# Two-unit groups of products and a placement of the weight loads by release order, in an eight-core hybrid attention layer

## The chip, the cores and the metric

The program runs on the 8 cores of one Trainium2 chip. The metric is the device time of the slowest core in microseconds (us). No core waits for another: each computes its own piece of the output.

## What is computed

One decoder layer for 256 tokens of width 2048, in float32:

```
xn   = rmsnorm(x)
proj = xn @ w_in                      # latents, NSA q, 3 x (k, v), gates
y_mla = attention(16 heads, from the latents) @ w_proj_mla
y_nsa = (compressed + selected + window attention, 16 heads) @ w_proj_nsa
h    = x + (sig(g_mla) * y_mla + sig(g_nsa) * y_nsa) @ w_out
out  = h + (silu(rmsnorm(h) @ w_gate) * (rmsnorm(h) @ w_up)) @ w_down
```

With 256 tokens every weight is used once per core, so some 310 MB of weights stream through each core once.

## The kernel before

**Tiling.** Core n owns 64 tokens (n // 2) and one half of the output columns (n % 2). What all tokens need (keys, values, the compression branch) every core computes for all 256 tokens; everything else for its own 64. The products are cut into tiles (a range of weight columns, up to 512 wide, times the contraction), and a tile into units: usually two chunks of 128 rows. A unit of width 512 is 1024 columns, 512 KB; one of width 384 is 768 columns, 384 KB. There are 620 units, and each has its own DMA, before and after.

**Kinds of unit.** A wide unit (left side x or ckv, all 256 tokens) is split: ScalarE writes a high part into the buffer whi (split_hi, line 785; its copy is L783), VectorE writes the low part in place over the raw weights (split_lo, L1017), and TensorE makes three products of each (L1460, L1461, L1462), 12 matmuls a unit. A plain unit (own 64 tokens) goes to TensorE straight from the loaded weights in float32: L1470, 4 matmul records a unit. In the first stage I call a wide unit K and a plain one o.

**Order of the work.** schedule() (line 319) writes one list of units by hand, and every engine walks it. Phase 0 (units 0 to 203) is w_in: weave() (line 176) mixes 80 K and 124 o evenly, so that every K stands alone between one or two o, and 12 more o (COVER) follow. Phase 1 (line 470) weaves the attention pairs (per pair two wide units on ckv and two plain on cq) with 44 of the 54 units of the compression branch, and the last ten (TAIL) follow. Phase 2 is the two output projections with the NSA attention jobs between them, then w_out, the feed-forward gate and up, and the down product; all of these are plain units of 512 KB. Evictions, norms, transposes and attention steps are Steps that are put in the list at a position, "so many units after that unit" (add, empty, fill). The splits of a wide unit are issued up to AHEAD = 5 units ahead of its product; whi is a ring of 5 x 1024 columns.

**Where the loads go.** One loop on SyncE (lines 761 to 771) issues all loads in the order of the units, each behind one wait for the room that it writes to. A room of 1024 columns (4 KB a partition) is free again when the product of the unit in it is done. ring() (line 186) places the first part of the loads in raw, 8 rooms. Later, slots_later() (line 199) adds rooms where other tensors are dead (MORE_COLS, MORE_KB, line 78; more_room, line 540): 2 rooms at 48 KB after the last fk unit (position 277), 2 at 116 KB after the last ckv unit (286), 4 at 0 KB after the last MLA attention job, 3 at 16 KB after the second product of the value compression, 2 at 124 KB after its eviction. So it is 8 rooms up to position 277 and 21 at the end. SLOTS = 24 semaphores tell of landings. At position 20 (CONSTS_AT) the loop issues the six loads of constants; x itself comes in 8 pieces ahead of units 0, 2, ... 14. The step that splits and squares piece q stands in the list at position max(q - 1, 2q - 1 - AHEAD) (line 532); GpSimd's squares and sums of the pieces (L1327, L1328, L1331) end in the signal x_total.

**Memory that the change touches.** x_raw lies at 32 to 52 KB and is dead when x is split and summed (steps x_piece, signals x_lo and x_total); kT_n, the turned NSA keys, holds four groups in 16 KB from 32 KB on (line 658); xS and om at 72 KB (lines 665, 666); g_lat at 52 KB (line 656). TensorE waits in walk order: for the split (lo) or for the landing (loaded), then issues.

## Time and profile before

| what | us |
|---|---|
| median of three runs | 1034.57 (1029.6, 1034.57, 1065.58) |
| the profiled execution | 1030.7 |
| its span on the slowest core (core 3) | 1028.9 |
| spans of the 8 cores | 1022.8 to 1028.9 |
| TensorE busy | 885.5 |
| VectorE / ScalarE / GpSimd busy | 289.1 / 252.9 / 113.8 |
| moved by DMA | 314.12 MB, mean 305 GB/s |

The span runs from the first to the last instruction; 1.8 us of the execution lie around it. Busy TensorE is a model of pipelined matmuls: an engine that is "busy" 100% of a stretch had no gap, not necessarily its best pace. The DMA share is the mean busy share of the core's 16 DMA engines; GB/s is what they moved.

### The profile page before, as it was taken

How to read it: one execution, taken by the hardware profiler on the slowest of the kernel's cores; microseconds unless marked ns; L12 is line 12 of the kernel's file. 1: busy time of each engine (PE TensorE's matmuls, PEld its weight loads, DVE VectorE, ACT ScalarE, POOL GpSimd, SP SyncE). 2: the span in 40 equal slices, each digit the busy share in tenths (PEclk: the TensorE clock that was granted, in tenths of full speed). 3: DMA queues.
4: the chain of work that ended last, by engine and by line, in shares of the span. 5: the costliest groups of instructions: out<-in, count | busy, mean ns of one | idle time of the engine just before them, and what ended most of it. 6: DMA issues, size and time to landing. Idle time of an engine off the chain costs nothing.

```text
span 1028.9 us, 10997 instructions; the slowest of 8 cores (1022.8 to 1028.9 us)
## 1 busy us (share of the span) xinstructions
PE 885.5 (86%) x4110; PEld 411.7 (40%) x4110; DVE 289.1 (28%) x556; ACT 252.9 (25%) x559; POOL 113.8 (11%) x207
## 2 busy tenths in 40 slices
PE   5879999999999989999999999776767767677676
PEld 3546566666665455565544443111111111111111
DVE  5533354343223224455443321211111111111000
ACT  4323233433323233444323221110000000000000
POOL 6700001410000403132200000000000000000000
PEclk9989999999999999999999999999999999999999
DMA  8898899999999998888999999999999999999996
GB/s 263 252 290 275 275 288 267 302 314 318 319 312 326 286 303 258 258 281 260 308 340 313 344 285 333 317 344 321 329 328 319 336 327 332 324 335 322 331 331 248
DMA packets 91664, 314.12 MB, mean 305 GB/s; under 512 B 10335, under 2 KB 10591, under 8 KB 91547
## 3 DMA queue, kind: packets, MB, share of 16 engines
q1 hardware_dynamic: 91531, 312.89, 94.6%
q10 hardware_dynamic: 80, 0.52, 0.2%
q8 instruction: 33, 0.54, 0.2%
q14 instruction: 20, 0.16, 0.1%
HBM read 313.11 MB, written 0.26 MB: 305 GB/s over the span
## 4 chain that ended last, share of the span: by engine, by line
PE 55%; DMA 41%; DVE 1%; ACT 1%; issue 0%; SPq 0%; DVEq 0%; ACTq 0%
DMA more_raw<-w_half 24%; PE ps L1470 23%; DMA raw<-w_half 11%; PE ps L1460 9%; PE ps L1462 7%; PE ps L1461 7%; DMA raw<-w_shared 6%; PE ps L1575 4%; PE ps L1442 3%; PE ps L1610 2%; DVE wlo L1017 1%; ACT whi L783 1%; PE ps L1518 0%; PE ps L1465 0%; SPq L771 0%
## 5 line engine op out<-in xcount | busy, mean ns | idle before, releaser
L1017 DVE TENSOR_TENSOR wlo<-raw,whi 128x1024 fp32r<-128x1024 f32 (+2 forms) x95 | 107.6, 1133 | 214.5 <-ACT whi L783 214.3
L1470 PE MATMUL ps<-more_raw,hS 128*64 128x512 f32 x432 | 121.5, 647 | 53.0 <-DMA more_raw<-w_half 52.4
L783 ACT ACTIVATE whi<-raw 128x1024 fp32r<-128x1024 f32 (+2 forms) x95 | 91.2, 960 | 212.4 <-DMA raw<-w_shared 198.8
L1470 PE MATMUL ps<-raw,xS 128*64 128x512 f32 (+2 forms) x544 | 124.5, 567 | 14.4 <-DVE xT_lo L1033 11.1
L1460 PE MATMUL ps<-whi,xT_hi 128*128 128x384 f32 (+2 forms) x320 | 126.3, 395 | 5.8 <-DVE wlo L1017 5.8
L1462 PE MATMUL ps<-whi,xT_lo 128*128 128x384 f32 (+2 forms) x320 | 117.8, 368 | 0.0
L1461 PE MATMUL ps<-wlo,xT_hi 128*128 128x384 f32 (+2 forms) x320 | 117.7, 368 | 0.0
L783 ACT ACTIVATE tmp<-ps 64x512 f32<-64x512 f32 (+2 forms) x71 | 33.3, 469 | 282.4 <-PE ps L1470 282.0
L1470 PE MATMUL ps<-raw,hS 128*64 128x512 f32 x272 | 73.2, 616 | 30.2 <-DMA raw<-w_half 29.7
L1460 PEld LDWEIGHTS ps<-whi,xT_hi 128*128 128x128 f32 x320 | 61.1, 191 | 68.0 <-issue 42.1
L1470 PEld LDWEIGHTS ps<-more_raw,hS 128*64 128x64 f32 x432 | 23.4, 140 | 146.2 <-DMA more_raw<-w_half 124.2
L1462 PEld LDWEIGHTS ps<-whi,xT_lo 128*128 128x128 f32 x320 | 61.2, 191 | 6.6
L1461 PEld LDWEIGHTS ps<-wlo,xT_hi 128*128 128x128 f32 x320 | 61.4, 192 | 5.1
L1470 PEld LDWEIGHTS ps<-raw,xS 128*64 128x64 f32 x544 | 31.4, 137 | 63.7 <-issue 46.5
L1470 PEld LDWEIGHTS ps<-raw,hS 128*64 128x64 f32 x272 | 13.9, 134 | 85.7 <-DMA raw<-w_half 72.1
L1460 PE MATMUL ps<-whi,ckvT_hi 128*128 128x256 f32 x128 | 38.7, 303 | 5.1 <-DVE wlo L1017 2.9
L1470 PE MATMUL ps<-more_raw,fS 128*64 128x512 f32 x112 | 32.1, 658 | 11.1 <-DMA more_raw<-w_half 10.9
L1284 DVE TENSOR_TENSOR tmp<-ps,tmp 64x512 f32<-64x512 f32 x11 | 7.5, 683 | 120.9 <-ACT tmp L783 120.9
L1277 DVE TENSOR_TENSOR ff_g<-ps,tmp 64x512 f32<-64x512 f32 x11 | 7.5, 683 | 118.2 <-ACT tmp L783 118.2
L1470 PE MATMUL ps<-raw,fk 128*60 128x512 f32 (+1 forms) x192 | 38.2, 504 | 1.2 <-DMA raw<-w_shared 1.2
L1462 PE MATMUL ps<-whi,ckvT_lo 128*128 128x256 f32 x128 | 37.1, 290 | 0.0
L1461 PE MATMUL ps<-wlo,ckvT_hi 128*128 128x256 f32 x120 | 34.9, 291 | 0.0
(236 smaller groups left out, 912.8 us busy)
## 6 DMA issues: line engine op xcount, KB each, us to landing
raw<-w_shared SPq DMA_DIRECT2D x195, 512.0 KB, 6.8
more_raw<-w_half SPq DMA_DIRECT2D x155, 512.0 KB, 19.1
raw<-w_half SPq DMA_DIRECT2D x96, 512.0 KB, 19.3
raw<-w_shared SPq DMA_DIRECT2D x112, 384.0 KB, 6.2
more_raw<-w_shared SPq DMA_DIRECT2D x41, 512.0 KB, 10.1
raw<-w_shared SPq DMA_DIRECT2D x8, 448.0 KB, 6.2
raw<-w_shared SPq DMA_DIRECT2D x8, 432.0 KB, 5.8
x_raw<-xT SPq DMA_DIRECT2D x8, 320.0 KB, 10.8
```

The costliest lines, as they stand in the source:

```text
L783: return nc.scalar.activation(dst, src, ACT.Copy, **kw)
L1017: nc.vector.tensor_tensor(raw_of(u, wlo), raw_of(u, raw), hi_of(u).bitcast(F32), ALU.subtract).then_inc(sem["lo"], 1)
L1277: nc.vector.tensor_tensor(ff_g[:, s["n"] % 2, :], ps[s["tile"].banks[0]][TOP, :], tmp[TOP, s["tmp"], :], ALU.add).then_inc(sem["free_dve"], 1)
L1284: nc.vector.tensor_tensor(u, ps[s["tile"].banks[0]][TOP, :], u, ALU.add)
L1442: return nc.tensor.transpose(dst, src, ident[0:rows, 0:rows])
L1460: nc.tensor.matmul(dst, x_hi, w_hi, start=first and not (shared and t), stop=False, skip_group_check=shared)
L1461: nc.tensor.matmul(dst, x_hi, w_lo, start=False, stop=False, skip_group_check=shared)
L1462: ins = nc.tensor.matmul(dst, x_lo, w_hi, start=False, stop=last, skip_group_check=shared)
L1470: ins = nc.tensor.matmul(dst, x, w_hi, start=c0 + c < 2, stop=c0 + c >= tile.chunks - 2, skip_group_check=True)
L1575: return nc.tensor.matmul(dst, l, r, skip_group_check=True, **kw)
L1610: return nc.tensor.matmul(dst, l, r, skip_group_check=True, **kw)
```

## The change

Five things. (1) The list of phase 0 (woven as oo, KK, oo, KK, oo, oo, KK, ...), from position 10 on, is woven of groups of two units of one kind (KK, oo) in place of single ones; the first 4 K and 6 o (EARLY) stay as they were. In phase 1 the compression units go in twos, and the two cq units of a pair stand together. (2) Loads stay one per unit (LOAD_UNITS = 1), but SyncE waits only if the room's last unit is later than one that it has waited for. (3) places() replaces ring() and slots_later(): for each load in order it looks over all rooms, in cells of 128 columns, for the stretch whose last holder is released first. (4) More rooms: 2 at 72 KB from the start; 3 at 44 KB once x is split and summed; 3 at 32 KB after the last scores; all 5 rooms of whi after the last ckv unit; and the 2 + 2 at 116 KB and 4 + 3 at 0 KB as before. The 2 at 48 KB go. That is 10 rooms from the start, 13 after x, 32 at the end. To make place, kT_n holds three groups of keys (KEYS = 3), and the fourth group's keys wait for the scores of the first; xS and om move to 68 KB, g_lat to 112 KB, g_query to 116 KB. (5) AHEAD = 6, SLOTS = 40.

```diff
-MORE_COLS = (2 * UNIT, 2 * UNIT, 4 * UNIT, 3 * UNIT, 2 * UNIT)
-MORE_KB = (48, 116, 0, 16, 124)
-SLOTS = 24
-AHEAD = 5
+CELL = 128
+KEYS = 3
+ROOM_KB = (None, 72, 32, 0, 116)
+LOAD_UNITS = 1
+EARLY = (4, 6)
+SLOTS = 40
+AHEAD = 6
...
-def slots_later(units, places, more):
-    start = more[0][0]
-    out = {u: (0, places[u][0], places[u][1] and (places[u][1], "used")) for u in units if u.pos <= start}
-    free = list(more)
-    for k in range(RAW_COLS // UNIT):
-        u = max((u for u in out if out[u][1] < (k + 1) * UNIT and out[u][1] + size(u) > k * UNIT), key=lambda u: u.pos)
-        free.append((u.pos, 0, k * UNIT, u, "used"))
-    for u in units[len(out):]:
-        slot = min(free, key=lambda f: f[0])
-        free.remove(slot)
-        out[u] = (slot[1], slot[2], slot[3:])
-        free.append((u.pos, *slot[1:3], u, "used"))
+def in_groups(units, n=2):
+    return [units[k:k + n] for k in range(0, len(units), n)]
+def joined(groups):
+    return [u for g in groups for u in g]
+class Load:
+    def __init__(self, n, units):
+        self.n, self.units, self.pos = n, units, units[0].pos
+        self.about = {"tile": units[0]["tile"], "chunk": units[0]["chunk"], "m": sum(u["m"] for u in units)}
+    def __getitem__(self, name):
+        return self.about[name]
+def loads_of(units):
+    out = []
+    for n, u in enumerate(units):
+        v = out[-1][-1] if out else None
+        if v and len(out[-1]) < LOAD_UNITS and v["tile"] is u["tile"] and v["chunk"] + v["m"] == u["chunk"] and n > sum(EARLY) and not u["alone"]:
+            out[-1].append(u)
+        else:
+            out.append([u])
+    return [Load(n, us) for n, us in enumerate(out)]
+def places(loads, rooms):
+    cells = [[[pos, None, first] for cols, pos, first in room for _ in range(cols // CELL)] for room in rooms]
+    out, seen, latest = {}, set(), -1
+    for load in loads:
+        n, best = -(-size(load) // CELL), None
+        for k, row in enumerate(cells):
+            for c in range(len(row) - n + 1):
+                free = max(cell[0] for cell in row[c:c + n])
+                edge = (c > 0 and row[c - 1][0] == row[c][0]) + (c + n < len(row) and row[c + n][0] == row[c + n - 1][0])
+                if best is None or (free, edge) < best[:2]:
+                    best = (free, edge, k, c)
+        free, _, k, c = best
+        assert free < load.pos, (free, load.pos)
+        took = cells[k][c:c + n]
+        waits = [w for cell in took for w in cell[2] if cell[1] is None and w not in seen]
+        waits = list(dict.fromkeys(waits))
+        seen.update(waits)
+        held = [cell[1] for cell in took if cell[1] is not None]
+        if held:
+            u = max(held, key=lambda u: u.pos)
+            if u.pos > latest:
+                waits.append((u, "used"))
+                latest = u.pos
+        if load.n >= SLOTS:
+            assert loads[load.n - SLOTS].units[-1].pos <= latest, load.n
+        out[load] = (k, c * CELL, waits)
+        for cell in took:
+            cell[0], cell[1] = load.units[-1].pos, load.units[-1]
...
-        more = [(delays.get(step, step.pos), k + 1, c, step, signal)
-                for k, (cols, step, signal) in enumerate(self.more_room) for c in range(0, cols, UNIT)]
-        self.raw_place = slots_later(units, ring(units, RAW_COLS), more)
+        self.loads = loads_of(units)
+        rooms = [[(cols, max([-1] + [delays.get(step, step.pos) for step, _ in first]), first) for cols, *first in room] for room in self.rooms]
+        self.load_place = places(self.loads, rooms)
+        self.raw_place = {}
+        for load in self.loads:
+            k, c, _ = self.load_place[load]
+            for u in load.units:
+                self.raw_place[u] = (k, c)
+                u.about["load"], u.about["opens"] = load, u is load.units[0]
+                c += size(u)
...
-    phase0 = weave(kv_units, own_units[:-COVER]) + own_units[-COVER:]
+    (kv0, own0), n0 = EARLY, len(own_units) - COVER
+    phase0 = weave(kv_units[:kv0], own_units[:own0])
+    phase0 += joined(weave(in_groups(kv_units[kv0:]), in_groups(own_units[own0:n0]))) + own_units[n0:]
...
-        mla += uk.units + uv.units + uq.units
+        mla += [uk.units, uv.units, uq.units]
...
-    phase1 = weave(mla, cmp_units[:-TAIL]) + cmp_units[-TAIL:]
+    phase1 = joined(weave(mla, in_groups(cmp_units[:-TAIL]))) + cmp_units[-TAIL:]
...
+            old = jobs[PAIRS + 2 * (g - KEYS) + 1] if g >= KEYS else None
+            kn_turns[g] = [sc.fill(start, max(d + 2 * br - 2, 2 * br), "turn_kn", ("act", "dve")[br], g=g, br=br, of=k_norms[g], old=old) for br in range(2)]
...
-    sc.more_room = list(zip(MORE_COLS, (fk_last, mla_uk_last, jobs[PAIRS - 1]["values"], w2v.last, cmp_v), ("used", "used", "valued", "used", "free_dve")))
+    x_done = [(x_steps[-1], "x_lo"), (x_steps[-1], "x_total")]
+    sc.rooms = [
+        [(RAW_COLS,)],
+        [(2 * UNIT,)],
+        [(3 * UNIT, (jobs[-1]["scores"], "scored")), (3 * UNIT, *x_done)],
+        [(4 * UNIT, (jobs[PAIRS - 1]["values"], "valued")), (3 * UNIT, (w2v.last, "used"))],
+        [(2 * UNIT, (mla_uk_last, "used")), (2 * UNIT, (cmp_v, "free_dve"))],
+        [(HI_COLS, (mla_uk_last, "used"))],
+    ]
...
+                for step, signal in sc.load_place[load][2]:
                     sp.wait_ge(sem[signal], step.at[signal])
-                src = A["w_half" if mine else "w_shared"][off:off + P * size(u)].rearrange("(p n) -> p n", p=P)
-                sp.dma_start(raw_of(u, raw), src).then_inc(loaded[u.pos % SLOTS], 16)
+                src = A["w_half" if mine else "w_shared"][off:off + P * size(load)].rearrange("(p n) -> p n", p=P)
+                sp.dma_start(load_dst(load), src).then_inc(loaded[load.n % SLOTS], 16)
...
+                    if s["old"]:
+                        act.wait_ge(sem["scored"], s.past(s["old"]["scores"], "scored"))
+                    copy(kT_n[:, s["g"] % KEYS, :, s["br"], :], fill_keys(s)).then_inc(sem["fill_act"], 1)
```

## Rows read from the trace of the kernel before

**Rows 1.** Page, the chain that ended last, by engine

```profile
PE 55%; DMA 41%; DVE 1%; ACT 1%; issue 0%; SPq 0%; DVEq 0%; ACTq 0%
```

**Rows 2.** Windows by stage, all engines, core 3

```profile
core 3: us, PE busy (x) PEld busy (x) DVE busy (x) ACT busy (x) POOL busy (x), PEclk, DMA share, GB/s
0.00:60.00 60.00, 38.96 (x156) 23.01 (x157) 29.77 (x31) 22.16 (x45) 37.41 (x39) 0.96 0.90 266
60.00:200.00 140.00, 140.00 (x654) 90.82 (x653) 57.48 (x117) 49.70 (x82) 13.50 (x28) 0.98 0.92 278
200.00:340.00 140.00, 139.46 (x652) 85.73 (x650) 46.45 (x56) 48.90 (x82) 14.29 (x28) 1.00 1.00 318
340.00:390.00 50.00, 42.62 (x234) 24.29 (x233) 13.43 (x22) 15.48 (x36) 15.63 (x20) 0.96 0.94 295
390.00:490.00 100.00, 99.49 (x622) 60.15 (x622) 50.16 (x119) 41.83 (x118) 24.97 (x71) 0.99 0.82 262
490.00:600.00 110.00, 109.15 (x559) 52.04 (x559) 42.73 (x129) 35.14 (x113) 7.43 (x23) 1.00 0.98 320
...
650.00:1000.00 350.00, 246.30 (x930) 51.53 (x928) 38.27 (x62) 29.82 (x59) 0.55 (x1) 0.97 1.00 328
```

**Rows 3.** DMA issues of the page: KB each, median us from issue to landing

```profile
raw<-w_shared SPq DMA_DIRECT2D x195, 512.0 KB, 6.8
more_raw<-w_half SPq DMA_DIRECT2D x155, 512.0 KB, 19.1
```

**Rows 4.** SyncE's own waits, 390 to 490 us: us in total, times, longest

```profile
SPq L771 <- PE ps L1470: 50.4, 39, 4.3
SPq L771 <- PE ps L1462: 33.6, 11, 6.2
```

**Rows 5.** SyncE's own waits, 540 to 600 us

```profile
SPq L771 <- PE ps L1470: 46.1, 24, 3.4
```

**Rows 6.** Groups of the page: busy us, mean ns of one, idle before

```profile
L1470 PE MATMUL ps<-raw,xS 128*64 128x512 f32 (+2 forms) x544 | 124.5, 567 | 14.4 <-DVE xT_lo L1033 11.1
L1460 PE MATMUL ps<-whi,xT_hi 128*128 128x384 f32 (+2 forms) x320 | 126.3, 395 | 5.8 <-DVE wlo L1017 5.8
```

**Rows 7.** Chain in order of time near 230 us: start us, us, what

```profile
228.28 1.87 PE ps L1470 x8
230.14 0.37 PE ps L1460
230.51 0.17 PE ps L1461
...
232.42 1.01 PE ps L1470 x4
```

**Rows 8.** SyncE's timeline at the start: start us, us, what it issues

```profile
23.78 14.37 SPq L771 DMA_DIRECT2D raw<-w_shared  x6
38.19 0.92 SPq L764 DMA_DIRECT2D tables<-tables  x1
...
41.77 28.02 SPq L771 DMA_DIRECT2D raw<-w_shared  x14
```

**Rows 9.** GpSimd's timeline, the last squares and sums of x

```profile
43.72 3.15 POOL L1331 TENSOR_TENSOR x_sq<-x_sq 128x384 f32<-128x384 f32 x2
```

**Rows 10.** DMA queues, 20 to 42 us

```profile
DMA packets 2469, 7.02 MB, mean 319 GB/s; under 512 B 276, under 2 KB 322, under 8 KB 2468
```

**Rows 11.** DMA queues, 42 to 56 us

```profile
DMA packets 973, 2.75 MB, mean 197 GB/s; under 512 B 112, under 2 KB 322, under 8 KB 973
```

**Rows 12.** TensorE's timeline: start us, us, what, idle before and its releaser

```profile
55.48 1.54 PE L1470 MATMUL ps<-raw,xS 128*64 128x384 f32 x4 [3.28 <-DMA raw<-w_shared]
59.40 0.80 PE L1460 MATMUL ps<-whi,xT_hi 128*128 128x512 f32 x1 [2.38 <-DVE wlo L1017]
...
360.99 1.07 PE L1470 MATMUL ps<-raw,fk 128*60 128x512 f32 x4 [1.17 <-DMA raw<-w_shared]
364.92 0.36 PE L1460 MATMUL ps<-whi,ckvT_hi 128*128 128x256 f32 x1 [2.86 <-DVE wlo L1017]
```

More of the change, by code:

```diff
@@ L164, in __init__ @@
         starts = list(range(0, chunks - singles, per_unit)) + list(range(chunks - singles, chunks)) + [chunks]
-        self.units = [Step("unit", ("used",) if plain else ("hi", "lo", "used"), tile=self, chunk=c, m=c1 - c, first=c == 0, last=c1 == chunks)
+        self.units = [Step("unit", ("used",) if plain else ("hi", "lo", "used"), tile=self, chunk=c, m=c1 - c, first=c == 0, last=c1 == chunks, alone=c1 - c < per_unit)
                       for c, c1 in zip(starts, starts[1:])]
@@ L494, in schedule @@
         if p % 2 == 0:
-            kn_turns[g] = [sc.fill(start, max(d + 2 * br - 2, 2 * br), "turn_kn", ("act", "dve")[br], g=g, br=br, of=k_norms[g]) for br in range(2)]
+            old = jobs[PAIRS + 2 * (g - KEYS) + 1] if g >= KEYS else None
+            kn_turns[g] = [sc.fill(start, max(d + 2 * br - 2, 2 * br), "turn_kn", ("act", "dve")[br], g=g, br=br, of=k_norms[g], old=old) for br in range(2)]
         q = sc.fill(start, d + NSA_AT - 2, "turn_q", "act", which="nsa", p=p, of=nsa_q_norm, old=jobs[-1])
@@ L548, in transfers @@
     out, offset = [], {False: 0, True: 0}
-    for u in sc.units:
-        mine = u.pos >= sc.first_half_unit
-        out.append((u, mine, offset[mine]))
-        offset[mine] += P * size(u)
+    for load in sc.loads:
+        mine = load.pos >= sc.first_half_unit
+        out.append((load, mine, offset[mine]))
+        offset[mine] += P * size(load)
     return out, offset[False], offset[True]
@@ L648, in build @@
         qT = over("qT", [HALF, 2, P], F32, 31)
-        more_raw = [over(f"more_raw{k}", [P, n], F32, kb) for k, (n, kb) in enumerate(zip(MORE_COLS, MORE_KB))]
-        more_wlo = [over(f"more_wlo{k}", [P, n], F32R, kb) for k, (n, kb) in enumerate(zip(MORE_COLS, MORE_KB))]
-        raw, wlo = [raw_ring, *more_raw], [wlo_ring, *more_wlo]
+        rooms = [(k, sum(part[0] for part in room), ROOM_KB[k]) for k, room in enumerate(sc.rooms[:-1]) if k]
+        raw = [raw_ring] + [over(f"more_raw{k}", [P, n], F32, kb) for k, n, kb in rooms] + [whi_raw]
+        wlo = [wlo_ring] + [over(f"more_wlo{k}", [P, n], F32R, kb) for k, n, kb in rooms] + [whi_wlo]
         x_raw = over("x_raw", [P, KD, TOKENS], F32, 32)
@@ L655, in build @@
         lat_q = over("lat_q", [OWN, RANK], F32, 36)
-        g_lat = over("g_lat", [P, 2, RANK], F32, 52)
+        g_lat = over("g_lat", [P, 2, RANK], F32, 112)
         fk = over("fk", [P, FK_CHUNKS, CROWS], F32, 32)
-        kT_n = over("kT_n", [HALF, 2, GROUPS, 2, SEQ], F32, 32)
+        kT_n = over("kT_n", [HALF, KEYS, 2, 2, SEQ], F32, 32)
         kc_in = over("kc_in", [P, TT, GROUPS, 2 * P], F32, 56)
@@ L758, in _ @@
             sp.dma_start(gcols[:], A["gcols"]).then_inc(gcols_in, 16)
[L759 to L768 removed]
+            for load, mine, off in LOADS:
+                for u in load.units:
+                    if u.pos % 2 == 0 and u.pos < 2 * X_PIECES:
+                        x_piece(u.pos // 2)
+                    if u.pos == CONSTS_AT:
+                        for dst, src in consts:
+                            sp.dma_start(dst, src).then_inc(const_in, 16)
+                for step, signal in sc.load_place[load][2]:
                     sp.wait_ge(sem[signal], step.at[signal])
[L770 to L771 removed]
+                src = A["w_half" if mine else "w_shared"][off:off + P * size(load)].rearrange("(p n) -> p n", p=P)
+                sp.dma_start(load_dst(load), src).then_inc(loaded[load.n % SLOTS], 16)
             for s in sc.walk("sp"):
@@ L1215, in _ @@
                     dve.wait_ge(sem["filled"], s.past(s, "filled"))
-                    nc.vector.tensor_copy(kT_n[:, :, s["g"], s["br"], :], fill_keys(s)).then_inc(sem["fill_dve"], 1)
+                    if s["old"]:
+                        dve.wait_ge(sem["scored"], s.past(s["old"]["scores"], "scored"))
+                    nc.vector.tensor_copy(kT_n[:, s["g"] % KEYS, :, s["br"], :], fill_keys(s)).then_inc(sem["fill_dve"], 1)
                 elif k == "scores":
@@ L1583, in _ @@
                             mm(SC, qT[:, c, :], kcT[:, c, :], start=False, stop=c == 1)
-                            ins = mm(S[:, :], qT[:, c, :], kT_n[:, c, g, :, :].rearrange("p b n -> p (b n)"), start=False, stop=c == 1)
+                            ins = mm(S[:, :], qT[:, c, :], kT_n[:, g % KEYS, c, :, :].rearrange("p b n -> p (b n)"), start=False, stop=c == 1)
                     else:
```

30 lines of the change are left out of this document (14 added, 16 removed).

## The prediction

> **What bounds the kernel now.** I read the chain first: TensorE 55%, DMA 41% of the span [rows 1]. An average of this kind hides stages, so the windows by stage come next [rows 2]. The reader is to see two kernels in them. Up to about 600 us TensorE has no gap to speak of, and the DMA engines are busy only 0.90, 0.92, 1.00, 0.94, 0.82 and 0.98 of the stages. From 650 us on TensorE is busy 246.3 of 350 us and the DMA share is 1.00 at 328 GB/s: the weights alone set the pace, and the end. So a microsecond is won only where the DMA engines stop idling before that. The idle time is (1 - share) x length: 6.0 us in 0 to 60, 11.2 in 60 to 200, 0 in 200 to 340, 3.0 in 340 to 390, 18.0 in 390 to 490, 2.2 in 490 to 600, about 40 in all. What stops the DMA is room: SyncE waits 84 of 100 us in 390 to 490 for products to free one [rows 4], and 46.1 of 60 us late in phase 2 [rows 5]. A load is then 6.8 us from issue to landing, against 19.1 us when the queue is deep [rows 3].
>
> I sum against the profiled execution (1030.7 us; span 1028.9 and 1.8 around it). The median of the runs shown, 1034.57, lies 0.4% above it, and the lowest run, 1029.6, 0.1% below. 2% is about what a measurement can tell from no change: that is 1010.1 against the profiled execution.
>
> **(a) Groups of two in phase 0.** From a plain run to a wide one and back TensorE loses time. Two o take 1.87 us of the chain, one takes 1.01: so 0.86 each and 0.15 on entering. The first matmul of a K takes 0.37 against 0.17 us: 0.20 on entering [rows 7]. A pair of switches costs 0.35 us. L1460 has 320 records of phase 0, 80 K at 4 each; L1470 has 544, 136 o [rows 6]. Before, each of the 80 K is a run of its own. After, the first 4 stay single and 76 make 38 runs: 42, so 38 pairs fewer, 13.3 us of TensorE. In phase 1 the wide units still stand alone between the pairs of compression units, so there the switches stay; I take 0 (bounds -1 for a step now late by a unit, +1 for an adjacent pair).
>
> The DMA must follow. From 60 to 340 us its need is 280 - 11.2 = 268.8 us, TensorE's after the change 280 - 13.3 = 266.7. So this stage gives 11.2, not 13.3: it becomes bound by the DMA. The lower bound is half of 13.3, 6.7, if the idle 11.2 us, all before 200 us, can't be carried as a lead into 200 to 340, where the share is 1.00 already.
>
> **(b) The stop of SyncE at load 17.** This is where I differ from the plain reading of the change. The loop issues in order, so one wait for a room holds everything behind it. I placed the first loads with the rule of places(): K takes 8 cells, o takes 6, and the order is o K o K o o K o K o, then oo KK oo KK oo. Loads 0 to 10 fill the 10 rooms of the start. Load 11 goes where unit 0 lay, 12 to unit 1's, 13 to 3's, 14 to 2's, 15 to 4's, 16 to 6's. For load 17 (a K, 8 cells) the stretch with the least planned release is the new room at 44 KB, planned for position 7 (2 x 7 - 1 - AHEAD), against 8 for that of units 7 and 8. Its real release is x_total, the end of GpSimd's sums at 43.72 + 3.15 = 46.87 us [rows 9]. GpSimd works on x without a pause from some 10 us on, so earlier pieces of x don't help. Now compare: before, the last of six loads (units 14 to 19) goes at 38, the constants follow from 38.19, load 20 goes at 41.77 [rows 8]. After, load 17 goes at 46.9, with three loads at some 0.45 us the constants start at 48.3, and load 20 goes at 51.8: 10.0 us later. The DMA was full up to 42 us (319 GB/s) [rows 10]; loads 17 to 19 are 1.3 MB of that, 4.1 us, so now it runs dry at about 38 and idles 9 us. The constants then take their slow stretch as before (197 GB/s over 14 us) [rows 11]. Unit 20 was late already: TensorE waited 3.28 us for it at 55.48 and 2.38 at the K behind it [rows 12]. Now it lands about 10 us later. So the start costs 9 to 10 us of both engines; I take -9.5. Bounds: 0 (if the transfers ahead are slower than I think and still fill the queue), -12 (if TensorE's clock falls to its lower level twice).
>
> (a) and (b) together: 11.2 - 9.5 = 1.7, taken as 2 at 340 us.
>
> **(c) 340 to 390 us.** Twelve plain units in a row outrun 8 rooms: TensorE waits 1.17 and 2.86 us [rows 12]. More rooms would cover this if they were full, but by (a) the DMA has no lead at 340. It can use its 3.0 idle us: 0 to 4.0, taken 2.
>
> **(d) Rooms in phase 1.** 13 rooms in place of 8 up to position 277. Five rooms are 5 x 0.524 MB = 2.62 MB, at 328 GB/s 8.0 us, and the stage has 18.0 idle us, of which they can take 8.0. TensorE sets the pace here, so the rest stays idle. Bounds 5 (leftover cells: a room of 16 cells holds two o, not 2.7) to 8; taken 8.
>
> **(e) The five rooms of whi and the others.** They come at position 286, about 490 us. Another 8.0 us of loads would fit, but from 490 us on only 2.2 us and some 1 us around 600 are idle. Bounds 0 to 3.2, taken 3. The three rooms of the old keys come when the DMA idles no longer: 0. The longer queue after 650 us gives nothing, since the share is 1.00.
>
> **What the other edits cost.** KEYS = 3: ScalarE and VectorE wait for the scores of pair 1, planned some 13 positions before; behind them stand evictions of two banks; cover enough, 0 (if gone, one score late, 2 us). AHEAD = 6 with a whi of five rooms moves splits by a unit: 0 to 1. Moved xS, om, g_lat: no instruction. Fewer waits on SyncE: it is not the bound, 0.
>
> **Sum.** 2 + 2 + 8 + 3 = 15 us off: 1030.7 - 15 = 1015.7, say 1016.
>
> One rule of the Trainium skill speaks to the rate in these stages. The row first: with all eight cores streaming and the share at 1.00 a core gets 328 GB/s, and in the stage with share 0.82 it gets 262, which is 320 per full share [rows 2]. HBM Reference, section Specifications (TRN2), says that the two cores of a pair share some 716 GB/s, about 358 each, and that one alone gets more. By this, idle time of one core is the other's bandwidth, and filling it lengthens every transfer. Going by the rows, the per-share rate doesn't rise when both idle more, and the sum stands; going by the rule, the fourth rival below would have its cause.
>
> **Rivals.**
> *No stop at the start.* The queue stays fed over the wait for x_total, or the load that meets it comes later than my hand placement says. Then (a) counts in full: 11 + 2 + 8 + 3 = 24, 1007. For it: my placement is, and (b) rests on one row. Against: the room is planned for position 7 and is real at 46.87 us; one of these early loads must meet it.
> *Every cover holds.* As this, and the waits at 55 and 361 us go too: 13.3 + 4 + 8 + 3.2 + 4 = 32.5, 998. Against: DMA full at 200 to 340.
> *The lead is never built.* The stop costs 12, (a) gives only its 6.7, (c) 0, (d) 5, (e) 2: 1.7 off, 1029. For it: the share of 1.00 in 200 to 340.
> *The streams get in each other's way (slower).* Place: 60 to 490 us, where now all cores would stream almost without idle time. Price: each 1% off the full-share rate is 4.3 us over these 430 us. It eats the 15 us at 3.5%; at 5% it costs 21.5 us, and the result is 1015.7 + 21.5 = 1037. For it: the rate per full share is 302 GB/s in 60 to 200 (278 / 0.92) and 318 in 200 to 340, below 328. Against: those stages have shorter rows (384 KB units), and 390 to 490, with 512 KB units, has 320 at 0.82.
>
> **How the numbers follow.** Forecast 1016: 0.50, own range 1010 to 1022. No stop: 0.22. Every cover: 0.06. No lead: 0.17. Slower: 0.05. Faster by over 2% are the second and third and a tenth of the first: 0.22 + 0.06 + 0.05 = 0.33. Slower by over 2% (1051) needs a rate 8% down: 0.03, and 0.64 is within 2%. The range for 8 in 10 leaves out the last case, most of the every-cover case and the end of the no-lead case: 1002 to 1028.
>
> **What would show it.** (b): SyncE's timeline has a gap before a load at 46.9 us, the constants start near 48 and not at 38.19, TensorE's wait near 55 us moves to about 65. (a): near 230 us the chain shows L1470 and 24 matmuls of K in turn, and last wide product of phase 0 ends some 2 to 4 us earlier than before. (c): smaller waits near 361 us. (d): SyncE's waits in phase 1 stay, the share rises from 0.82. (e): share 1.00 from 490 us on. After that the same 328 GB/s to the end. I am wrong if the constants are issued at 38 us, if the share in 60 to 200 stays at 0.92, or if the rate at full share falls.

## The result, and the profile after

| | before | after |
|---|---|---|
| median, us | 1033.03 | 1018.68 |
| runs, us | 1029.6 to 1065.58 | 1017.15 to 1019.75 (four) |
| the profiled execution, us | 1030.7 | 1017.15 |
| its span on the slowest core | 1028.9 (core 3) | 1015.3 (core 5) |

The runs of before are the three shown above and one more, 1031.48. The ratio is 0.9871, 95% interval 0.9836 to 0.9906; it leaves out the execution at 1065.58 us, which was in the chip's slower state. The gain is 14.4 us by the medians of all runs, 13.3 by the ratio, 13.5 by the two profiled executions. The forecast was 1016, 14.7 under the profiled execution; the range was 1002 to 1028. In this code the helper lines have moved: L1470 is now L1552 (plain products), L1460, L1461 and L1462 are L1542, L1543 and L1544 (wide products), L771 is L844 for SyncE's waits for a signal and L846 for its waits for a product and its loads.

Windows by stage of the changed kernel, columns as in [rows 2]:

```profile
core 5: us, PE busy (x) PEld busy (x) DVE busy (x) ACT busy (x) POOL busy (x), PEclk, DMA share, GB/s
0.00:60.00 60.00, 39.55 (x150) 24.27 (x150) 28.66 (x29) 21.31 (x44) 35.61 (x38) 0.91 0.76 217
60.00:200.00 140.00, 131.48 (x632) 89.95 (x632) 58.65 (x120) 49.43 (x82) 13.66 (x22) 0.95 0.95 297
200.00:340.00 140.00, 135.86 (x662) 91.08 (x660) 45.63 (x55) 49.70 (x82) 17.38 (x33) 0.99 0.98 319
340.00:390.00 50.00, 46.29 (x253) 25.88 (x252) 13.72 (x22) 15.49 (x36) 16.85 (x23) 0.97 0.95 311
390.00:490.00 100.00, 99.53 (x642) 61.24 (x641) 54.17 (x125) 42.07 (x121) 23.72 (x68) 1.00 0.86 287
490.00:600.00 110.00, 108.48 (x552) 51.26 (x553) 39.98 (x126) 35.95 (x117) 7.25 (x23) 1.00 0.99 320
...
650.00:1000.00 350.00, 245.90 (x950) 50.70 (x948) 36.80 (x58) 29.72 (x59) 0.55 (x1) 1.00 1.00 331
```

The reader is to see two things. The first stage moves less than before, 217 GB/s against 266 [rows 2]: a loss. From 60 to 490 us each stage moves more (by 1 GB/s only in 200 to 340), above all 287 against 262 in 390 to 490. The last stage is the same stream, 331 against 328 GB/s.

SyncE's timeline at the start, to set beside [rows 8]:

```profile
22.15 4.95 SPq L846 DMA_DIRECT2D raw<-w_shared  x3
46.07 0.33 SPq L846 DMA_DIRECT2D more_raw<-w_shared  x1
46.44 0.90 SPq L846 DMA_DIRECT2D raw<-w_shared  x2
47.38 0.43 SPq L841 DMA_DIRECT2D tables<-tables  x1
...
51.93 1.11 SPq L846 DMA_DIRECT2D more_raw<-w_shared  x2
```

SyncE's own waits, 0 to 60 us (us in total, times, longest):

```profile
SPq L844 <- POOL x_sq L1413: 18.9, 1, 18.9
```

The DMA queues, 20 to 47 us in 40 slices (busy tenths, then GB/s):

```profile
DMA  9899989999999899999999730000010000000000
GB/s 288 277 335 363 335 292 386 322 355 333 322 343 312 302 394 302 290 290 367 351 326 367 275 140 36 0 0 0 0 24 0 0 0 0 0 0 0 0 0 0
DMA packets 1805, 5.22 MB, mean 193 GB/s; under 512 B 208, under 2 KB 208, under 8 KB 1804
```

Load 17 goes at 46.07 us, and the DMA engines stand empty from about 37 us until then. What it does to TensorE is in its timeline (idle before and its releaser in brackets), beside [rows 12]:

```profile
66.73 2.83 PE L1552 MATMUL ps<-more_raw,xS 128*64 128x384 f32 x8 [8.24 <-DMA more_raw<-w_shared]
71.34 0.79 PE L1542 MATMUL ps<-whi,xT_hi 128*128 128x512 f32 x1 [1.78 <-DVE wlo L1096]
71.93 0.63 PE L1543 MATMUL ps<-wlo,xT_hi 128*128 128x512 f32 x1
...
75.58 0.40 PE L1543 MATMUL ps<-wlo,xT_hi 128*128 128x512 f32 x1
```

One wide matmul takes 0.63 us right after the wait and 0.40 four microseconds later. The granted clock of 60 to 200 us is 0.95, against 0.98 before, 4.2 us of the 140, part of which lies in the wait itself. So the wait costs a second time, by the clock.

The chain near 230 us, to set beside [rows 7]:

```profile
229.47 1.87 PE ps L1552 x8
231.34 0.37 PE ps L1542
231.71 0.17 PE ps L1543
...
235.70 3.58 PE ps L1552 x16
239.28 0.37 PE ps L1542
```

A wide run now lasts 235.70 - 231.34 = 4.36 us for 24 matmuls, where two single ones, at 0.37 and eleven times 0.173 (that is 3.99 / 23), took 4.55. Four plain units take 3.58, where two pairs took 3.74. Each pair of switches still costs 0.35.

Where the time came from, unit by unit (when unit n had landed and when TensorE had used it, changed kernel minus kernel before, in the two profiled executions, us): unit 29: +10.1 and +10.0; unit 100: -0.3 and +5.7; unit 203, the end of the woven part of phase 0: +1.2 and +5.3; unit 240: -3.9 and -1.8; unit 276: -8.7 and -4.9; unit 384, in w_out: -11.6 and -2.7; the last: -13.5 and -13.5. So up to some 350 us TensorE is later than before, and the gain is made behind that.

### The profile page after: what moved, and what is told of

It is laid out like the page before. It is cut to its first block, busy times and chain, and to the rows that moved or that the text cites. A ratio compares the mean times of both kernels' runs of the same rounds, so it can differ in the third digit from the quotient of the medians.

```text
span 1015.3 us, 11001 instructions; the slowest of 8 cores (1007.2 to 1015.3 us)
## 1 busy us (share of the span) xinstructions
PE 865.8 (85%) x4110; PEld 415.6 (41%) x4110; DVE 289.4 (29%) x556; ACT 251.4 (25%) x559; POOL 115.0 (11%) x207
## 4 chain that ended last, share of the span: by engine, by line
PE 54%; DMA 39%; POOLq 2%; POOL 1%; issue 1%; DVE 1%; SPq 1%; ACT 1%; DVEq 0%
PE ps L1552 23%; DMA more_raw<-w_half 19%; DMA whi_raw<-w_half 8%; PE ps L1542 7%; DMA raw<-w_half 7%; PE ps L1543 7%; PE ps L1544 7%; DMA raw<-w_shared 5%; PE ps L1658 4%; PE ps L1524 3%; POOLq L1382 2%; PE ps L1693 2%; POOL x_sq L1413 1%; POOL x_sq L1410 0%; SPq L841 0%
## 5 line engine op out<-in xcount | busy, mean ns | idle before, releaser
L1552 PE MATMUL ps<-more_raw,hS 128*64 128x512 f32 x432 | 117.1, 620 | 49.8 <-DMA more_raw<-w_half 49.1
L1542 PE MATMUL ps<-whi,xT_hi 128*128 128x384 f32 (+2 forms) x320 | 124.0, 387 | 7.6 <-DVE wlo L1096 6.7
L1544 PE MATMUL ps<-whi,xT_lo 128*128 128x384 f32 (+2 forms) x320 | 119.0, 372 | 0.0
L1096 DVE TENSOR_TENSOR wlo<-raw,whi 128x1024 fp32r<-128x1024 f32 (+2 forms) x68 | 77.0, 1137 | 109.6 <-ACT whi L858 109.5
L858 ACT ACTIVATE whi<-raw 128x1024 fp32r<-128x1024 f32 (+2 forms) x68 | 64.7, 954 | 110.1 <-DMA raw<-w_shared 106.1
L1543 PE MATMUL ps<-wlo,xT_hi 128*128 128x384 f32 (+2 forms) x232 | 86.8, 374 | 0.0
L1552 PE MATMUL ps<-raw,xS 128*64 128x384 f32 (+2 forms) x328 | 72.1, 556 | 13.6 <-DVE xT_lo L1112 13.6
L1542 PEld LDWEIGHTS ps<-whi,xT_hi 128*128 128x128 f32 x320 | 62.0, 194 | 45.1 <-issue 22.3
L1552 PEld LDWEIGHTS ps<-more_raw,hS 128*64 128x64 f32 x432 | 22.2, 135 | 140.7 <-DMA more_raw<-w_half 118.3
L1544 PEld LDWEIGHTS ps<-whi,xT_lo 128*128 128x128 f32 x320 | 62.0, 194 | 6.8
L1552 PE MATMUL ps<-more_raw,xS 128*64 128x512 f32 (+2 forms) x216 | 50.8, 579 | 9.9 <-DMA more_raw<-w_shared 8.2
L1552 PE MATMUL ps<-raw,hS 128*64 128x512 f32 x152 | 41.0, 617 | 17.4 <-DMA raw<-w_half 17.2
L1096 DVE TENSOR_TENSOR more_wlo<-more_raw,whi 128x1024 fp32r<-128x1024 f32 (+2 forms) x28 | 31.5, 1125 | 59.4 <-ACT whi L858 59.2
L1552 PE MATMUL ps<-whi_raw,hS 128*64 128x512 f32 x120 | 33.2, 631 | 16.7 <-DMA whi_raw<-w_half 16.6
L1543 PEld LDWEIGHTS ps<-wlo,xT_hi 128*128 128x128 f32 x232 | 45.6, 197 | 4.2
L1552 PE MATMUL ps<-more_raw,fS 128*64 128x512 f32 x106 | 29.1, 615 | 13.2 <-DMA more_raw<-w_half 12.7
L1552 PEld LDWEIGHTS ps<-raw,xS 128*64 128x64 f32 x328 | 20.8, 138 | 46.6 <-issue 31.7
L858 ACT ACTIVATE whi<-more_raw 128x1024 fp32r<-128x1024 f32 (+2 forms) x28 | 27.4, 980 | 47.0 <-DMA more_raw<-w_shared 44.6
L1542 PE MATMUL ps<-whi,ckvT_hi 128*128 128x256 f32 x128 | 37.4, 292 | 0.4 <-DVE wlo L1096 0.4
```

Source lines behind the costliest of these rows:

```text
L858: return nc.scalar.activation(dst, src, ACT.Copy, **kw)
L1096: nc.vector.tensor_tensor(raw_of(u, wlo), raw_of(u, raw), hi_of(u).bitcast(F32), ALU.subtract).then_inc(sem["lo"], 1)
L1542: nc.tensor.matmul(dst, x_hi, w_hi, start=first and not (shared and t), stop=False, skip_group_check=shared)
L1543: nc.tensor.matmul(dst, x_hi, w_lo, start=False, stop=False, skip_group_check=shared)
L1544: ins = nc.tensor.matmul(dst, x_lo, w_hi, start=False, stop=last, skip_group_check=shared)
L1552: ins = nc.tensor.matmul(dst, x, w_hi, start=c0 + c < 2, stop=c0 + c >= tile.chunks - 2, skip_group_check=True)
```

## The experiments

Ten edited kernels and, twice, the changed kernel itself ran on three chips. The kernel before had medians of 1023.46, 1042.83 and 1031.72 us there, so only times of one chip are compared directly. On the first two chips some pairs of cores spend a stage of some 160 us at a granted clock of 0.81; in the kernel before such cores are 22 to 23 us longer. To compare in spite of it I take the mean span of all cores whose mean granted clock is 0.976 or more (the *undisturbed cores*), less the same mean of the kernel before on the same chip; cores with one such stage (mean clock 0.954 to 0.97) are compared with such cores of the kernel before. The kernel before has 1016.9, 1017.2 and 1024.8 us on its undisturbed cores on the three chips. Below, "by cores" means this difference. Where two such differences from different chips are subtracted, the result rests on the kernel before being a fair yardstick for each; the changed kernel, at -13.6 on one chip and -12.9 on another, says that it holds to about 1 us there. The first chip has no run of the changed kernel.

My theory: the stop at load 17 costs some 10 us, groups give some 11, the early rooms 8, those of whi up to 3. The rivals are that the stop is hidden, that the groups give nothing by themselves, and that the gain is due to the rooms alone.

**The changed kernel again.** No edit; on the second chip and on the third.

> The changed kernel itself, beside the others on one chip. All theories: ratio to before 0.984 to 0.991, load 17 goes out at some 46 us behind the wait for the sums of x.

1046.3 us median (1027.85 to 1087.8) beside 1042.83; too many executions hold the low stage for a ratio. By cores -13.6 (24 of its core runs).

> The changed kernel itself once more, as the measure for the three others on this chip. Ratio 0.983 to 0.991 of the kernel before; SyncE stops at load 17 until about 46 us; on cores whose mean granted clock is at least 0.97, a span 4 to 14 us under that of the kernel before.

1018.51 us (1016.95 to 1021.49) beside 1031.72, ratio 0.9877 [0.9857, 0.9896]; by cores -12.9. So the gain was measured three times: 13.3 us by the ratio of the result, then 13.6 and 12.9 by cores.

**No stop.** The three rooms at 44 KB are planned for when the sums of squares are used, and no early load meets them.

```diff
-    x_done = [(x_steps[-1], "x_lo"), (x_steps[-1], "x_total")]
+    x_done = [(x_steps[-1], "x_lo"), (x_steps[-1], "x_total"), (sc.x_sums, "x_summed")]
```

> The changed kernel, but the room at 44 KB is planned with the step that really frees it (the sums of x, position 16), so a later load meets it. Theory (the stop at load 17 costs both engines about 10 us, and the stage up to 340 us has no slack to give them back): no wait of SyncE on the sums before the constants, constants issued near 38 us, the first K after unit 203 some 8 us earlier than in the changed kernel, the end 8 us earlier, ratio to before about 0.979. Rival (the idle DMA time of 60 to 200 us had absorbed the stop already: by unit 100 the changed kernel's loads land when those of before do): the end moves by 0 to 3 us, ratio about 0.986.

On the first chip: 1015.47 us (1015.02 to 1035.31), ratio 0.9925 [0.9907, 0.9942]. SyncE's timeline:

```profile
22.23 9.74 SPq L846 DMA_DIRECT2D raw<-w_shared  x6
32.01 0.78 SPq L841 DMA_DIRECT2D tables<-tables  x1
```

The stop is gone: the constants go at 32.01 us, 6.2 earlier than before the change, since the new rooms already serve here. In phase 0 this is what was hoped for, with unit 203 used 13.5 us earlier than in the profile of before and unit 240 18.2. Then it is given back, and the windows show where (core 3):

```profile
60.00:200.00 140.00, 140.00 (x694) 96.86 (x692) 60.32 (x122) 51.07 (x88) 22.04 (x38) 1.00 0.95 302
200.00:340.00 140.00, 138.68 (x683) 90.19 (x682) 46.39 (x58) 51.90 (x84) 18.48 (x24) 1.00 1.00 331
340.00:390.00 50.00, 50.00 (x261) 28.34 (x258) 19.39 (x39) 16.11 (x48) 14.64 (x32) 0.82 0.94 313
390.00:490.00 100.00, 99.53 (x560) 60.73 (x560) 45.30 (x105) 36.65 (x110) 20.41 (x61) 0.81 0.70 230
```

From 342 to 502 us TensorE has hardly a gap and a granted clock of 0.81; a slower TensorE frees rooms later, and the DMA share falls to 0.70. All eight cores of this execution show it, and 30 of the 32 core runs have a mean clock that says the same (28 of one such stage, 2 of two). By cores with one stage the kernel is at -27.8 (28 core runs against 4 of before), by the two undisturbed ones at -29.3. So the stop costs 14 to 16 us against the changed kernel's -13 and -13.6 on the other chips, and the median shows only part of it, because the low stage, rare in the kernel before on this chip, is the rule here.

**Rooms without groups.** Both lists woven of single units, as before; the stop stays.

```diff
-    phase0 = weave(kv_units[:kv0], own_units[:own0])
-    phase0 += joined(weave(in_groups(kv_units[kv0:]), in_groups(own_units[own0:n0]))) + own_units[n0:]
+    phase0 = weave(kv_units, own_units[:n0]) + own_units[n0:]
...
-    phase1 = joined(weave(mla, in_groups(cmp_units[:-TAIL]))) + cmp_units[-TAIL:]
+    phase1 = weave(joined(mla), cmp_units[:-TAIL]) + cmp_units[-TAIL:]
```

> The changed kernel with the lists of phase 0 and 1 woven of single units as before; rooms, placement and the stop stay. Theory (38 pairs of switches at 0.35 us are 13 us of TensorE, of which the DMA lets some 8 through by unit 203, and less by the end, since after the stop the DMA is as late as TensorE): 5 us slower than the changed kernel, ratio to before about 0.991. Rival (the stage is bound by the DMA, so switches cost nothing): the same as the changed kernel, 0.987. Other rival (the order in twos does harm by its bursts): faster than the changed kernel.

1041.2 us median (1023.5 to 1100.49); ratio 1.0008 [0.9985, 1.0031]; by cores +2.2 (32 against 52; the 8 cores with one low stage, against 4, are at -1.8). Parts two to five of the change without the first are worth nothing. In this order the stop comes at load 19 and not 17: SyncE issues it at 45.28 us, the constants follow at 45.66, and TensorE's longest wait behind it is 5.76 us.

**Groups without rooms.** The kernel before with the two lists of the changed one: 8 rooms, SLOTS = 24, AHEAD = 5, no stop.

```diff
...
-    phase0 = weave(kv_units, own_units[:-COVER]) + own_units[-COVER:]
+    kv0, own0, n0 = 4, 6, len(own_units) - COVER
+    phase0 = weave(kv_units[:kv0], own_units[:own0])
+    phase0 += joined(weave(in_groups(kv_units[kv0:]), in_groups(own_units[own0:n0]))) + own_units[n0:]
...
-    phase1 = weave(mla, cmp_units[:-TAIL]) + cmp_units[-TAIL:]
+    phase1 = joined(weave(mla, in_groups(cmp_units[:-TAIL]))) + cmp_units[-TAIL:]
```

> The kernel of before with the lists woven in twos alone: 8 rooms up to position 277, 21 at the end, no stop at load 17. Theory: TensorE saves up to 13 us by unit 203, but four o in a row outrun 8 rooms, so some 8 are left; nothing is added later; ratio about 0.992, end 8 us earlier. Rival (with 8 rooms the bursts starve TensorE, also of its clock): 0.998 to 1.005.

1040.9 us (1021.14 to 1062.28), no ratio; by cores +0.4 (30 against 52), by the 6 with one low stage -4.4 against 4. The groups alone are worth nothing that these runs can show either, where 8 us was expected.

**Neither the stop nor groups.** The edits of the first and of the second experiment together.

> No stop at load 17 (room at 44 KB planned with the real end of the sums of x) and the lists woven of single units: rooms alone, without the stop. Theory (switches are worth their 0.35 us only where the DMA can follow; without the stop it can): unit 203 is used 8 to 13 us later than in the kernel with groups and without the stop; TensorE then waits less often for nothing and keeps its clock or not. If the granted clock falls to 0.81 in phase 1 here too, the fall does not come from the groups but from the gapless stage. Ratio 0.985 to 0.992. Rival (groups are worth nothing): unit 203 within 3 us of the kernel with groups.

1031.02 us (1030.14 to 1032.94), ratio 0.9892 [0.9875, 0.991]; by undisturbed cores -10.4, by cores with one low stage -11.7. Against rooms without groups (on the first chip) this puts the stop at 12.6; against no stop with groups it puts the groups at 16 to 19.

**Groups with 8 rooms in phase 0.** As no stop, but the rooms at 44 KB and 72 KB come only after the last fk unit.

```diff
-    x_done = [(x_steps[-1], "x_lo"), (x_steps[-1], "x_total")]
+    x_done = [(x_steps[-1], "x_lo"), (x_steps[-1], "x_total"), (fk_last, "used")]
...
-        [(2 * UNIT,)],
+        [(2 * UNIT, (fk_last, "used"))],
```

> The changed kernel with its five early rooms (72 and 44 KB) given only from the last fk unit on: 8 rooms up to there, 32 at the end, no stop at load 17. Theory: the early rooms carry the 8 us of phase 1 and the lead that phase 0 needs for the groups; against the changed kernel unit 29 is 10 us earlier, units 240 to 301 some 8 us later, and the end 3 to 8 us later: ratio 0.990 to 0.996. Rival (the rooms at the end decide, and the early ones only brought the stop): as fast as the changed kernel or faster, 0.987 or below.

1040.8 us (1031.8 to 1081.7), ratio 0.9946 [0.9893, 0.9999] on this chip, yet by undisturbed cores +8.3 (66 against 46; spans of 1011.6 to 1038.2, a wide spread) and by the 10 cores with one low stage +0.1. The ratio differs in sign because every execution of the kernel before has the low stage on some core of this chip, and half of the ten of this kernel have none. So the total is settled only as far as this: no gain, by either kind of core. The stage is clear in the profile (core 5):

```profile
60.00:200.00 140.00, 134.37 (x656) 91.80 (x654) 56.83 (x118) 48.49 (x83) 12.18 (x27) 0.99 0.91 278
200.00:340.00 140.00, 123.44 (x576) 84.18 (x576) 39.75 (x50) 43.13 (x75) 14.25 (x24) 0.93 0.84 274
```

With 8 rooms and groups TensorE idles 16.6 us of 200 to 340 and the DMA share is 0.84: both wait for each other. Before, with single units, it was 139.46 busy and 1.00 [rows 2].

**Groups with 11 rooms.** As no stop, with the 2 rooms at 72 KB late.

```diff
-        [(2 * UNIT,)],
+        [(2 * UNIT, (fk_last, "used"))],
```

> Without the stop, and the two rooms at 72 KB come only after the last fk unit: 8 rooms from the start and 11 after x in phase 0. If groups of two need depth (they gained some 16 us with 10 and 13 rooms and lost with 8), 11 rooms should keep most of it: 2 to 6 us slower than with 13, so 1017 to 1022 where that version had 1015.5 against 1023. If it is only the early lead that counts and 11 rooms are as good as 13 from 60 us on: within 2 us of it. If it is slower than the kernel before (over 1025), then groups are worth something only with all the rooms.

1021.36 us (1019.82 to 1022.27), ratio 0.9899 [0.9884, 0.9914]; by cores -9.6. That is 18 us behind no stop with all rooms (-27.8, first chip), and 14 behind the kernel of this chip that has all rooms but no groups in phase 1 (-23.9, below), where I had expected 2 to 6. Neither is the same kernel on the same chip but for the two rooms. The windows (core 6):

```profile
60.00:200.00 140.00, 138.79 (x688) 96.04 (x688) 58.78 (x120) 50.91 (x87) 19.44 (x38) 1.00 0.94 290
200.00:340.00 140.00, 130.33 (x622) 86.74 (x618) 43.12 (x53) 47.47 (x77) 9.29 (x17) 0.98 0.96 306
```

TensorE in 200 to 340: 123.44 us busy with 8 rooms, 130.33 with 11, 138.68 with 13. Groups need depth, and with 13 rooms TensorE idles 1.3 us; no run had more.

**Without the rooms of whi.**

```diff
-        self.load_place = places(self.loads, rooms)
+        self.load_place = places(self.loads, rooms[:-1])
```

> The changed kernel without the five rooms of whi (27 rooms at the end in place of 32). Theory: the DMA has only some 3 us of idle time from 490 us on that these rooms can fill, so 3 us slower than the changed kernel, ratio about 0.990. Rival (a room is worth its transfer, 1.6 us each): 8 us slower, 0.995.

1036.01 us (1020.98 to 1095.72), ratio 1.005 [0.9952, 1.0149]; by cores -4.2 (22 against 52). Against the changed kernel's -12.9 and -13.6 these rooms are worth some 9 us, nearly three times my upper bound of 3.2; the 5 cores with one low stage say 6 (-8.0 against -13.8). The stage where they are missing:

```profile
490.00:600.00 110.00, 108.49 (x546) 49.99 (x542) 40.24 (x126) 34.33 (x109) 5.75 (x16) 1.00 0.93 299
```

The share is 0.93 and not 0.99, 6.6 us of idle DMA, with TensorE just as busy. Unit 384 has landed 5.2 us earlier than in the profile of before, and 11.6 with these rooms. The lead built before 490 us has to lie somewhere while TensorE, the slower one up to 600 us, catches up.

**Constants spread.** As no stop, with one constant ahead of each of loads 15 to 20 in place of six ahead of load 20.

```diff
-                    if u.pos == CONSTS_AT:
-                        for dst, src in consts:
-                            sp.dma_start(dst, src).then_inc(const_in, 16)
+                    if 0 <= u.pos - CONSTS_AT + 5 < len(consts):
+                        dst, src = consts[u.pos - CONSTS_AT + 5]
+                        sp.dma_start(dst, src).then_inc(const_in, 16)
```

> No stop at load 17, and the six loads of constants go out one each ahead of loads 15 to 20 in place of all six ahead of load 20. Theory: the DMA rate of 20 to 60 us rises, load 20 lands 2 to 4 us earlier than with the constants in one block, but the end moves by less than 3 us, since in phase 1 TensorE's granted clock is what is short (0.81 if the stage before has no gaps). Rival: the gain of 2 to 4 us reaches the end.

1036.71 us (1036.06 to 1076.54) beside 1042.83, no ratio. None of the 48 core runs was undisturbed; by cores with one low stage -26.1, against -27.8 without the edit. It gains nothing that these runs can show.

**Phase 1 of single units.** As no stop, with groups in phase 0 alone.

```diff
-    phase1 = joined(weave(mla, in_groups(cmp_units[:-TAIL]))) + cmp_units[-TAIL:]
+    phase1 = weave(joined(mla), cmp_units[:-TAIL]) + cmp_units[-TAIL:]
```

> Without the stop (room at x planned with the sum of the squares), groups of two in phase 0 only; phase 1 woven of single compression units as before the change. Theory A (the stage of granted clock 0.81 after 340 us comes because TensorE has no gap any more from 60 us on): the clock still falls to 0.8 somewhere between 340 and 600 us on most cores, time 1013 to 1020 at a kernel before of 1023 to 1033. Theory B (the new order of phase 1 draws it): no such stage, time 1000 to 1008. In phase 1 itself the groups were put at nothing, so without the clock the time should not differ from that of the groups by over 2 us.

1006.31 us (1005.54 to 1007.38), ratio 0.9756 [0.9741, 0.977]; by cores -23.9. This is the fastest version, 12 us under the changed kernel beside it (11 by cores). By cores it lies 4 behind no stop with both kinds of groups (-27.8), so the groups of phase 1, which the prediction had at nothing, may be worth some 4 us where the clock stays high; that compares two chips. None of its 32 core runs has a low stage (core 6):

```profile
200.00:340.00 140.00, 137.86 (x678) 89.94 (x678) 45.27 (x56) 50.21 (x81) 15.46 (x23) 1.00 1.00 327
340.00:390.00 50.00, 46.28 (x267) 25.83 (x264) 18.10 (x36) 18.73 (x51) 14.63 (x31) 0.97 1.00 329
390.00:490.00 100.00, 100.00 (x634) 60.39 (x634) 50.35 (x122) 40.01 (x119) 24.14 (x68) 1.00 0.84 265
490.00:600.00 110.00, 109.12 (x544) 49.32 (x542) 36.94 (x116) 33.61 (x104) 2.85 (x10) 1.00 1.00 325
```

**A run of 4 plain units.** As no stop, with COVER = 4 in place of 12.

```diff
-COVER = 12
+COVER = 4
```

> Without the stop, and only 4 in place of 12 plain units stand in a row at the end of phase 0; the other 8 are mixed into it. Theory A (TensorE without a gap draws the low granted clock): still a stage at 0.81 on most cores, 1012 to 1020. Theory C (it is the run of plain units, which keeps TensorE busy without any wait for a split, just ahead of it): no such stage or a later one, 1000 to 1008. For the transfers: the run of 12 is 384 KB a unit of 0.86 us each and outruns them, the mix does not, so (c) would show as no gap near 361 us; but the first split of phase 1 needs ckv, so a wait of 2 to 8 us may take its place.

1010.73 us (1008.92 to 1011.78), ratio 0.9794 [0.9778, 0.981]; by cores -20.9, 3 behind phase 1 of single units. No low stage either.

**What draws the low stage.** My theory was a TensorE without a gap from 60 us on. The traces speak against it. The kernel before has as few gaps there (140.00 and 139.46 us busy of 140 [rows 2]), and in its profile the clock stays up. In one execution of *neither the stop nor groups*, cores 0, 1, 4 and 5 were spared and 2, 3, 6 and 7 were not, after the same work:

```profile
core 0: us, PE busy (x) PEld busy (x) DVE busy (x) ACT busy (x) POOL busy (x), PEclk, DMA share, GB/s
60.00:200.00 140.00, 140.00 (x668) 90.33 (x664) 58.75 (x120) 48.16 (x85) 19.11 (x33) 1.00 0.91 291
200.00:340.00 140.00, 138.69 (x648) 85.81 (x644) 43.13 (x52) 47.66 (x78) 10.17 (x17) 1.00 0.96 313
390.00:490.00 100.00, 100.00 (x651) 62.85 (x650) 48.74 (x119) 40.16 (x123) 26.75 (x78) 1.00 0.85 270
...
core 2: us, PE busy (x) PEld busy (x) DVE busy (x) ACT busy (x) POOL busy (x), PEclk, DMA share, GB/s
60.00:200.00 140.00, 140.00 (x667) 90.48 (x666) 59.02 (x121) 49.12 (x86) 18.64 (x32) 1.00 0.96 290
200.00:340.00 140.00, 139.04 (x646) 85.79 (x646) 43.10 (x52) 46.46 (x76) 10.38 (x19) 1.00 0.99 314
390.00:490.00 100.00, 100.00 (x562) 61.08 (x559) 42.92 (x101) 36.17 (x108) 22.11 (x65) 0.81 0.82 234
```

And the stage also comes after gaps: in *groups without rooms* on cores 2 and 3 from 47 us, right behind the waits of the start, and in the changed kernel itself on cores 4 to 7 from 355 us, after its stop. How often it came, in core runs: on the first chip 30 of 32 without the stop, 16 of 48 with rooms without groups, 10 of 40 with groups without rooms, 10 of 32 without the rooms of whi, 4 of 56 in the kernel before; on the second 24 of 48 in the changed kernel, 20 of 32 with neither the stop nor groups, 14 of 80 with 8 rooms, 48 of 48 with the constants spread, 90 of 136 before; on the third none of 184 in any kernel. So the two kernels with groups in both phases, 13 rooms, the run of 12 and no stop met it most, and the two that kept the groups of phase 0 but changed the order of phase 1 or the run of 12 ran only on the chip where nothing met it. Whether one of these or the chip decides stays open.

## Why the prediction was right, and where its steps were not

By undisturbed cores, with the comparison each number is from (us; minus is a gain):

| step | predicted | measured |
|---|---|---|
| (a) groups | -11.2 | -15.1 (changed kernel less rooms without groups); -16 to -19 without the stop; +0.4 with 8 rooms |
| (b) the stop | +9.5 | +12.6 (rooms without groups, with and without it); +14 to +16 with groups |
| (c) + (d) + (e) | -13 | -10.4 to -11.7 (neither stop nor groups) |
| of it the rooms of whi | -3 | -8.7 (changed kernel -12.9 less -4.2) |
| sum | -15 | -12.9 and -13.6 |

The time was right in part by luck: (a) and (b), both undersized, have opposite signs, and their sum, predicted at -2, is -2.5 by the first numbers of their lines. (The first numbers of the three lines are one way from the kernel before to the changed one, by no groups and no stop, then the stop, then the groups; so they add up to -12.9 of themselves. What they show is the split.) This is a sum of effects on the end, and the stage was not as forecast: at 340 us (a) and (b) were to leave a gain of 2, but unit 203 is used 5.3 us later than before, 2.2 in the profile of the third chip. From there to the end the changed kernel makes up 18.8 us in the first profile, where (c), (d) and (e) were to bring 13. So the later stages gave more than forecast and the first ones less; part of what the groups are worth appears only there.

**(b), right in mechanism, too small.** Load 17, the room at 44 KB, the signal x_total: 46.9 us was said and 46.07 happened; constants 48.3, 47.38 happened; the wait on TensorE near 65 us, 66.73 happened. Against the kernel before, the loss was sized well: unit 29 is used 10.0 us later, the wait of 8.24 us and the lower clock level behind it included. But without the stop unit 29 would have been used 4.0 us earlier than before, since the constants then go at 32.01 and not at 38.19. It is 4.0 with single units too, so it comes from the early rooms and not from the groups. This gain is what the step left out, and 10.0 + 4.0 = 14.0 is what the stop took there in the profiles (10.1 in the order of single units).

**(a), right in price, wrong in what it depends on.** 0.35 us a pair is what the chain shows, before and after. But the step treated this as a property of the list: 38 pairs, 13.3 us, limited by the DMA's idle 11.2. The three runs with 8, 8 and 11 rooms show that it isn't. With 8 rooms the groups give nothing (+0.4) or lose (+8.3, and in the stage a share of 0.84 where single units had 1.00). I read "share 1.00 in 200 to 340" as a limit of the DMA engines, which the groups could not touch; it was one order and one number of rooms in balance. For 8 rooms my lower bound of 6.7 should have been below nothing; that 13 were enough was not worked out. A likely reason is that a group of two wide units holds its rooms longer and then frees two close together, while a load here takes 9 to 10 us to land (it was 6.8 for the 512 KB units of `raw` [rows 3]); the runs show the dependence, not this reason. The check I gave, the last wide product of phase 0 2 to 4 us earlier, failed in the changed kernel: it ends at 346.2 us in one profile and at 343.1 in the other, against 343.3 before. Without the stop it ends at 327.4. Nor is the 0 for phase 1 confirmed: the runs without the stop hint at some 4 us, across two chips.

**(c), right in size as far as it can be read.** The waits of 1.17 and 2.86 us near 361 to 365 [rows 12] became 0.43, but one of 2.92 us for kT_m stands at 378.70, where it was 0.72. All waits of TensorE in 340 to 400 are 3.7 us (4.6 in the profile of the third chip), against 7.4.

**(d) and (e), the sum nearly right, the split wrong.** I counted each room as bytes where the DMA idles, and gave the rooms of whi only the 3.2 us of idle time left behind 490 us. A lead is not won once: rooms that filled early in phase 1 must still be there when TensorE is the slower one again. From 490 to 600 us the DMA idles 7.7 us without the rooms of whi (110 x 0.07) and 1.1 with them, so it seems that most of (d)'s 8 was only worth something by (e); no run took the rooms of phase 1 alone away. The share in 390 to 490 rose from 0.82 to 0.86, and SyncE's waits there stayed, as said.

**The rivals.** *No stop* did not happen, since SyncE stopped where my placement had it; built on purpose it gives 1006.31 in its best form (groups in phase 0 only), 25.4 under the kernel before of its chip, where the rival had 24; as it stood in the rival it gives 8.0 on a chip with the low stage. *The lead is never built* fell: unit 384 has landed 11.6 us earlier. *The streams get in each other's way* fell too: per full share the rate is 297 / 0.95 = 313 in 60 to 200, 326 in 200 to 340 and 334 in 390 to 490, against 302, 318 and 320. So filling the idle time didn't lower the rate here, and it ends at 331 GB/s with share 1.00. HBM Reference, section Specifications (TRN2), in the Trainium skill puts two cores at some 358 GB/s each. No stage shown here reaches that, 331 being the highest. One of my signs of being wrong came near: the share in 60 to 200 is 0.95, but in the profile of the third chip it is 0.92 as before, at 296 GB/s against 278.

## What to carry to other kernels

A gain on the compute side that regroups work must be priced together with the number of buffers: measure it at the depth that it will have, as here the groups were worth nothing with 8 rooms and 15 to 19 us with 13 (10 from the start). An in-order queue of loads inherits the latest release among all rooms, so let no early load meet a room whose release is real only much later than planned; here one tuple more in a table gained 12 to 16 us by undisturbed cores, though less in the median of a chip with the low stage. And a lead in loads is worth only the rooms in which it can be kept until the stage in which the DMA sets the end.

## What the runs showed of the hardware that I had not expected

The granted clock has a third value beside 0.5 and 1.0 of full speed (1.2 and 2.4 GHz): 0.81, held for some 160 us (342 to 502 us without the stop, 47 to 209 with groups without rooms). In it the wide products of 256 columns follow each other evenly every 0.13 us (no stop, at 402 us), and every 0.12 at 1.00 (phase 1 of single units, at 401 us). It ends with TensorE as busy as it was: 158.5 of 159 us in the stage, 12.00 of 12 behind it at clock 1.00. It comes to pairs of neighbouring cores, 0 and 1, 2 and 3, and so on: over all executions whose cores are on record, 384 pairs, both cores had it or neither, and 133 pairs had it. Without the stop it gave back most of the gain on one chip, and no wait in the profile says so; only the clock does. The profiled execution of before has 0.96 and 0.99 in 340 to 490 us [rows 2].

Chips differ as well: the same kernel before has a mean span of 1024.8 us on the undisturbed cores of one and 1016.9 and 1017.2 on those of the two others, a difference of more than half of this change, and the one with the longest span is the one that never showed the low stage.
